# A third buffer for high parts, and one-hots ahead of the transpose, in an expert layer

**Profiler page.** One profiled execution on the slowest core, in us unless ns is written; L12 is line 12 of the kernel. 1 busy time (PEld: TensorE's weight loads), 2 busy tenths in 40 slices (PEclk: granted clock), 3 DMA queues, 4 the chain that ended last, 5 costly groups with the idle time before them and its releaser, 6 DMA issues.

```text
span 2453.4 us, 33207 instructions
## 1 busy us (share of the span) xinstructions
PE 2307.6 (94%) x12935; PEld 1958.8 (80%) x12935; DVE 1534.7 (63%) x2567; ACT 893.1 (36%) x1175; POOL 1130.3 (46%) x554
## 2 busy tenths in 40 slices
PE   6999999959888999999999999999999999999998
PEld 4998899747648987787778878888788888888886
DVE  4766579455722167887899887775555555555552
ACT  3434455561222133323345444455332232222221
POOL 0333246154623246556655765455554444444441
PEclk8999999988998999999999999999999999999999
DMA  7221122647654345555547886686665554455440
GB/s 269 69 87 54 57 72 69 187 139 221 192 189 121 83 121 143 129 154 130 136 131 183 246 249 191 170 216 184 237 229 205 191 202 178 182 204 205 188 154 35
DMA packets 307405, 392.67 MB, mean 160 GB/s; under 512 B 14545, under 2 KB 257637, under 8 KB 302914
## 3 DMA queue, kind: packets, MB, share of 16 engines
q1 hardware_dynamic: 212162, 302.86, 40.5%
q10 hardware_dynamic: 91664, 75.54, 9.5%
q0 software_dynamic: 3456, 12.58, 1.6%
HBM read 305.70 MB, written 81.26 MB: 158 GB/s over the span
## 4 chain that ended last, share of the span: by engine, by line
PE 56%; DVE 4%; POOL 3%; DMA 2%; ACT 1%; issue 1%; ACTq 0%; DVEq 0%
PE bank L2589 28%; PE bank L2046 22%; PE bank L2540 3%; DVE work L2266 2%; POOL utL_hid L2036 2%; DMA work<-sample_rows_dram 1%; DVE work L2269 1%; PE bank L2545 1%; DVE ut_hid L2025 1%; PE bank L2527 1%; POOL work L2224 0%; DVE work L2339 0%; ACT utH_hid L2032 0%; DMA work<-in_peer_u_dram,eu_sm 0%; POOL work L1967 0%
## 5 line engine op out<-in xcount | busy, mean ns | idle before, releaser
L2036 POOL TENSOR_TENSOR utL_hid<-ut_hid,utH_hid 128x1024 fp32r<-128x1024 f32 x128 | 348.0, 2719 | 329.5 <-ACT utH_hid L2032 328.9
L2046 PE MATMUL bank<-pH,utH_hid 128*128 128x512 f32 x1024 | 407.0, 397 | 13.4 <-POOL utL_hid L2036 13.4
L2046 PE MATMUL bank<-pH,utL_hid 128*128 128x512 f32 x1024 | 399.7, 390 | 0.0
L2046 PE MATMUL bank<-pL,utH_hid 128*128 128x512 f32 x1024 | 399.6, 390 | 0.0
L2589 PE MATMUL bank<-area,work 128*128 128x512 f32 x1536 | 350.8, 389 | 0.0
L2589 PEld LDWEIGHTS bank<-area,work 128*128 128x128 f32 x1536 | 288.3, 188 | 59.9
L2025 DVE STREAM_TRANSPOSE ut_hid<-u_hid 128x1024 f32<-128x1024 f32 x128 | 158.8, 1241 | 146.8 <-POOL utL_hid L2036 127.1
L2202 POOL TENSOR_TENSOR pL<-work,pH 128x1024 fp32r<-128x1024 f32 x64 | 155.1, 2423 | 193.8 <-ACT pH L2445 193.7
L824 POOL TENSOR_TENSOR wL_in<-wb_in,wH_in 128x1024 fp32r<-128x1024 f32 x52 | 129.4, 2488 | 243.7 <-ACT wH_in L777 243.7
L864 PE MATMUL ps_in<-hH_in,wH_in 128*128 128x260 f32 x816 | 238.2, 292 | 2.4 <-DVE projarea L915 1.4
L2046 PEld LDWEIGHTS bank<-pH,utH_hid 128*128 128x128 f32 x1024 | 193.0, 188 | 56.5 <-POOL utL_hid L2036 18.7
(11 more groups left out here) (533 smaller groups left out, 4457.8 us busy)
## 6 DMA issues: line engine op xcount, KB each, us to landing
u_hid<-in_peer_u_dram SPq DMA_DIRECT2D x256, 256.0 KB, 5.0
work<-in_peer_v_dram SPq DMA_DIRECT2D x64, 1024.0 KB, 4.9
hidden_dram<-ge_hid ACTq DMA_DIRECT2D x64, 512.0 KB, 3.1
gates_dram<-area ACTq DMA_DIRECT2D x16, 2048.0 KB, 10.3
wb_in<-in_w_in_dram SPq DMA_DIRECT2D x26, 1024.0 KB, 5.3
wstage<-in_w_ada_dram SPq DMA_DIRECT2D x32, 512.0 KB, 4.9
area<-hidden_dram SPq DMA_DIRECT2D x16, 1024.0 KB, 6.8
area<-gates_dram SPq DMA_DIRECT2D x16, 1024.0 KB, 8.7
```

Source lines behind the costliest of these rows:

```text
L2036: self.nc.gpsimd.tensor_tensor(self.utL[:, u % 2], self.ut[:, u % 2], self.utH[:, u % 2].bitcast(F32), ALU.subtract).then_inc(self.low, 1)
L2046: mm = self.nc.tensor.matmul(self.pa[u % 2][:, :], w[:, u % 2, k, :], x[:, k, :], start=(n == 0), stop=(n == 3 * KD - 1))
```

**Timings so far.**

| what | value |
|---|---|
| median of three runs | 2454.54 us (2453.94 to 2455.65) |
| profiled execution, its own time | 2455.18 us |
| its span | 2453.4 us |
| TensorE busy | 2307.6 us (94%) |
| VectorE busy | 1534.7 us (63%) |
| ScalarE busy | 893.1 us (36%) |
| GpSimd busy | 1130.3 us (46%) |
| stretch of the units | 865.7 to 1738.8 us |

**Task.**

```python
qry = jnp.einsum('td,de->te', xb, w_query).reshape(PEER_BLOCK, PEER_HEADS, 2, D_KEY // 2)
s = jnp.einsum('thjd,jkd->thjk', qry, keys)
s_top, i_top = lax.top_k(s, PEER_TOPK)
cand = s_top[:, :, 0, :, None] + s_top[:, :, 1, None, :]
...
best, pos = lax.top_k(cand, PEER_TOPK)
idx = jnp.take_along_axis(cand_idx, pos, axis=-1)
gates = jax.nn.softmax(best, axis=-1)
u = peer_u[idx]
act = jax.nn.gelu(jnp.einsum('thkd,td->thk', u, xb), approximate=False)
return jnp.einsum('thk,thkd->td', gates * act, peer_v[idx])
```

**Modification.**

`utH` gets a third buffer, and the high part of unit u + 2, not u + 1, is made in ScalarE's unit u. `move_low` now waits by itself until TensorE is done with the unit that held its buffer of `utL`. VectorE turns unit u + 3, not u + 2, in its unit u: ahead of the unit's selection where the unit has no gates, and behind its one-hots where it has. `ut` and `utL` keep two buffers.

```diff
-        self.utH = sb("utH", [P, 2, KD, P], F32R)
+        self.utH = sb("utH", [P, 3, KD, P], F32R)
...
     def move_high(self, act, u):
         act.wait_ge(self.turned, u + 1)
-        if u >= 2:
-            act.wait_ge(self.hidden, u - 1)
-        self.nc.scalar.activation(self.utH[:, u % 2], self.ut[:, u % 2], ACT.Copy).then_inc(self.high, 1)
+        if u >= 3:
+            act.wait_ge(self.hidden, u - 2)
+        self.nc.scalar.activation(self.utH[:, u % 3], self.ut[:, u % 2], ACT.Copy).then_inc(self.high, 1)
...
     def move_low(self, pool, u):
         pool.wait_ge(self.high, u + 1)
+        if u >= 2:
+            pool.wait_ge(self.hidden, u - 1)
...
             dve.wait_ge(kept, 17)
+            H.turn(dve, 2)
             for u in range(UNITS):
-                if u + 2 < UNITS:
-                    H.turn(dve, u + 2)
+                if u + 3 < UNITS and not QUADS[u]:
+                    H.turn(dve, u + 3)
...
                 for q in QUADS[u]:
                     one_hots(q)
+                if u + 3 < UNITS and QUADS[u]:
+                    H.turn(dve, u + 3)
                 select_samples(u)
                 samples(u)
...
-                if n == 11:
-                    H.move_high(act, 0)
+                if n in (11, 13):
+                    H.move_high(act, (n - 11) // 2)
...
             for u in range(UNITS):
-                if u + 1 < UNITS:
-                    H.move_high(act, u + 1)
+                if u + 2 < UNITS:
+                    H.move_high(act, u + 2)
```

More of the change, by code:

```diff
@@ L2029, in move_high @@
         act.wait_ge(self.turned, u + 1)
-        if u >= 2:
-            act.wait_ge(self.hidden, u - 1)
-        self.nc.scalar.activation(self.utH[:, u % 2], self.ut[:, u % 2], ACT.Copy).then_inc(self.high, 1)
+        if u >= 3:
+            act.wait_ge(self.hidden, u - 2)
+        self.nc.scalar.activation(self.utH[:, u % 3], self.ut[:, u % 2], ACT.Copy).then_inc(self.high, 1)
     def move_low(self, pool, u):
         pool.wait_ge(self.high, u + 1)
-        self.nc.gpsimd.tensor_tensor(self.utL[:, u % 2], self.ut[:, u % 2], self.utH[:, u % 2].bitcast(F32), ALU.subtract).then_inc(self.low, 1)
+        if u >= 2:
+            pool.wait_ge(self.hidden, u - 1)
+        self.nc.gpsimd.tensor_tensor(self.utL[:, u % 2], self.ut[:, u % 2], self.utH[:, u % 3].bitcast(F32), ALU.subtract).then_inc(self.low, 1)
     def hide(self, pe, u):
@@ L2044, in hide @@
         for k in range(KD):
-            for w, x in ((self.utH, self.S.pH), (self.utH, self.S.pL), (self.utL, self.S.pH)):
-                mm = self.nc.tensor.matmul(self.pa[u % 2][:, :], w[:, u % 2, k, :], x[:, k, :], start=(n == 0), stop=(n == 3 * KD - 1))
+            for w, x in ((self.utH[:, u % 3], self.S.pH), (self.utH[:, u % 3], self.S.pL), (self.utL[:, u % 2], self.S.pH)):
+                mm = self.nc.tensor.matmul(self.pa[u % 2][:, :], w[:, k, :], x[:, k, :], start=(n == 0), stop=(n == 3 * KD - 1))
                 n += 1
@@ L2121, in expert_phase @@
         gb = [carve(sc, 2048, (P, NTB, JG, TB)), flat(H.u[1]).rearrange("p (a b c) -> p a b c", b=JG, c=TB)]
-        wH = [carve(sc, 4096, (P, JG, T), F32R), H.utH[:, :, :, :].rearrange("p a k n -> p (a k n)").rearrange("p (a b) -> p a b", b=T)]
+        wH = [carve(sc, 4096, (P, JG, T), F32R), H.utH[:, 0:2, :, :].rearrange("p a k n -> p (a k n)").rearrange("p (a b) -> p a b", b=T)]
         wL = [carve(sc, 6144, (P, JG, T), F32R), H.utL[:, :, :, :].rearrange("p a k n -> p (a k n)").rearrange("p (a b) -> p a b", b=T)]
```

**Forecast.** TensorE was taken to set the time in the 128 units, busy 843.88 of 875 us, so at most 31 us of waiting could go. 9 + 3.5 + 3 = 15.5 us off 2454.5 gives 2439 us, range 2430 to 2448.

**Outcome.** The edit hardly moved the run time (-0.35%).

The changed kernel takes 2447.26 us, median of 20 runs (2444.14 to 2464.88); the kernel before, run beside it, 2456.36 us, median of 20 (2450.26 to 2462.40). The ratio is 0.9965, 95% interval 0.9953 to 0.9978: faster by 0.35%, about 9 us, where 15.5 us were forecast. The profiled execution took 2445.25 us with a span of 2443.4 us, 10.0 us under that of before, and 9.5 us of these lie in the units.

A forecast was written before the change was run, and what follows sets the result against it.

The forecast's parts named there:

- The stall in the tiles: Tiles of 16 units: about 2.7 us lost per tile; three of four stalls vanish whole, the fourth partly, saving 9 us.
- a 4.43 us subtraction started at the end of a unit fits into the next unit's 5.48 us: Tiles: with three buffers GpSimd waits only for TensorE's progress, so its 4.43 us subtraction comes in time; part of the 9 us.
- VectorE later by a unit: Units: VectorE turns a unit further ahead, so its selection runs later against TensorE, without the Exp waiting long; no separate size.
- the way in which the prediction feared a slower kernel: Tiles: selection falls about a unit behind, Exp waits, VectorE enters its limiting stretch late; about 2460 us, chance of slower 0.05.
- The stretch in which VectorE is the limit: The stretch of units limited by VectorE keeps its work and gains nothing.
- The dots: Stretch of the sample dots: with one-hots first, about three transposes of 1.16 us leave the chain, saving 3.5 us.
- transposes leave the chain when the one-hots go first: Sample dots: the chain runs from a dot through a 1.16 us transpose into one-hots; about three leave it, 3.5 us.
- ScalarE out of the way: Entry into the gates and a later table load: ScalarE no longer stands ahead of GpSimd, saving another 3 us.

**Why the prediction was right in direction and too large.**

The main cause of the gain is the third buffer for the high parts, with the high part made one unit earlier. With it alone, and VectorE in its old order, the kernel took 2440.24 us beside 2455.16 us, ratio 0.9941 (0.9923 to 0.9959); with the new order of one-hots and transpose alone and two buffers 2454.40 us, ratio 0.9996 (0.9984 to 1.0008). The changed kernel, at 2447.26 us beside 2456.36 (ratio 0.9965), gains less than the buffer alone, because VectorE's transpose, moved one unit ahead of the selection, gives part of it back: with the transpose put behind the selection again, and nothing else changed, the kernel took 2436.86 us, ratio 0.9925 (0.9907 to 0.9943).

The forecast was 15.5 us off, to 2439 us, in a range of 2430 to 2448. The measured median lies in it, near its slow end, at a little over half the forecast gain; since terms missed in both directions, that it lies there is in part luck. Step by step, in the time from the Gelu of unit 0 to that of unit 127, which fell from 867.79 to 858.25 us in one trace of each kernel:

- **The stall in the tiles: its cause was right, its removal failed.** Forecast were 9 us, from the Exp that held up the next high part and through it GpSimd's subtraction. Units 0 to 62 gained 6.95 us, 1.74 in each of four tiles, and none of the stalls vanished whole. The step that failed is "a 4.43 us subtraction started at the end of a unit fits into the next unit's 5.48 us": the subtraction in the stall started 0.67 us behind the end of a unit, held up by a product of the selection on GpSimd, and it took 5.63 us. A subtraction undisturbed takes 2.40 us; this one starts 0.48 us after VectorE's find (a compare of 128x3200 elements in the selection) and takes 3.22 us longer, of 3.39 us of overlap. With the find split over two units and the start as late, it took 3.98 us, and 16 units took 87.40 us instead of 88.70. The 4.43 us were read as the price of the subtraction, but some 2 us of them were its overlap with the find in the old order.
- **VectorE later by a unit: noticed, but not priced.** The forecast said that the selection would run later "but not by so much that the Exp should wait long". In the second tile the Exp did not wait; the entry into the gates did, where TensorE needs the first one-hots. VectorE finished them only 0.82 us earlier than before (1221.62 against 1222.44), while TensorE had become 7.34 us earlier, so TensorE stood for 7.09 us. VectorE had come to the three instructions that end with these one-hots 3.02 us earlier, but they took 6.49 us instead of 4.29, with GpSimd busy for nearly all of that time (7.07 of 7.60 us); that GpSimd is why they were longer was not tested. TensorE's granted clock then averaged 0.70 for 9.2 us, and eight matmuls took 2.08 us instead of 1.16. Unit 63 came 1.68 us later than before. This is the start of the way in which the prediction feared a slower kernel; it went a part of that way.
- **The stretch in which VectorE is the limit: forecast nothing, and it changed.** Units 63 to 73 took 71.27 us instead of 78.53, which returned 7.26 of the 9.02 us by which the entry had grown, so that 1.76 us were lost. From the end of the first one-hots to unit 73 VectorE did nearly the same work, 106 instructions and 105 before, in 72.27 us of busy time instead of 78.56: nineteen compares of the one-hots took 1.28 us on average instead of 1.69. With the buffer alone units 63 to 73 took 72.96 us and with the order alone 78.06, so most of it came with the buffer. GpSimd was busy for less of that time (41.95 us instead of 50.69), which may be why the compares were shorter; no run tests it.
- **The first two are the missing size.** With the transpose behind the selection in every unit the tiles gained 11.85 us and units 62 to 73 gained 1.74 instead of losing 1.76: 8.38 us more in all. So the same buffers, with the selection not held behind the later subtraction, give what was forecast and a little more.
- **The dots: forecast 3.5 us, measured 1.96, and not by the way forecast.** The step that failed is that transposes leave the chain when the one-hots go first: the transpose of 1.23 us moved from behind the dot to ahead of it, and VectorE was busy throughout. What the traces differ by is TensorE's clock. Before, after waits of 1.40 and 2.01 us, eight matmuls and the unit behind them took 9.54 us at a granted clock of 0.67 on average, 2.91 us more than at full clock; in the trace of the changed kernel the clock did not fall there. That is more than the whole gain. Neither half of the change is needed for it: with the buffer alone the dots fell from 89.08 to 85.77 us and with the order alone to 85.40. Whether the change prevents the fall in every execution, one trace of each kernel does not show.
- **ScalarE out of the way: forecast 3 us, measured 1.3.** At the later table load the step from unit 111 to 112 fell from 8.72 to 7.45 us, and to 7.45 with the buffer alone too, but not with the order alone (8.75). At the entry into the gates, where the rest was expected, it did not show. Units 73 to 83 gained 1.19 us as well, all in the step from unit 73 to 74 (8.50 to 7.30), but the chain of before runs there through VectorE's one-hots and GpSimd's product, not through ScalarE; the buffer alone gained 0.49 there and the order alone nothing.

On what two engines do to each other, the page "SBUF — State Buffer" of the Trainium skill, section "Who interferes with whom", says that a VectorE instruction with two inputs in SBUF contends with a GpSimd one that reads SBUF. Its section "SBUF: two separate sides" says that whichever of the two starts first holds the shared ports for its whole length. The traces agree in both directions: in the changed kernel the find started 0.48 us first and the subtraction took 5.62 us; with the transpose behind the selection the subtraction started 0.20 us first, it took 2.39 us, and the find 5.54 instead of 3.45.

**What to carry to other kernels.**

A duration read inside a stall may hold the overlap with another engine: before it is used in a sum, take the undisturbed duration of the same instruction, add the longest instruction that can run beside it, and ask what the new order puts side by side. A deeper buffer gains where it cuts a wait, but each engine that is then sent further ahead in its own fixed order waits earlier for what frees its next buffer; here the look-ahead work was better kept behind the work that others wait for. Where the engine that limits the next stretch does not come earlier as well, time saved ahead of it turns into a wait at its door. And before a stretch that differs between two traces is put down to a change, compare the granted clock of both in it.

**What the runs showed of the hardware.**

VectorE's find and GpSimd's subtraction run almost one after the other: overlaps of 3.39, 1.72 and 2.19 us made the subtraction, which started second, longer by 3.22, 1.58 and 2.02 us. The first is the changed kernel, the second the one with the find split, and the last the kernel before (the find from 1024.10 to 1027.55, the subtraction of 4.42 us from 1025.36). Which of the two pays was decided by 0.2 to 0.5 us at the start, and for TensorE's stall in the tiles only the subtraction matters.

A single wait of TensorE of 7.09 us cost more than itself: with the lower clock after it, the step from unit 62 to 63 grew by 9.02 us, while a wait of 4.70 us, with the transpose behind the selection and also followed by eight matmuls of 2.08 us, made that step 12.67 us, 5.52 more than before. Shorter waits did not settle it: in the dots one of 2.14 us was followed by full clock in the changed kernel, one of 2.18 us by a granted clock of 0.81 with the find split, and one of 2.01 us, behind one of 1.40 us, by 0.67 in the kernel before.
